# Recomputing the queries' convolution halo in the own heads of a hybrid decoder layer

### Which function is being tuned?

```python
def causal_conv(u, w, b):          # ML_CONV = 4 taps
    C = u.shape[-1]
    out = lax.conv_general_dilated(u, w[:, None, :].astype(u.dtype), window_strides=(1,), padding=((ML_CONV - 1, 0),), dimension_numbers=('NWC', 'WIO', 'NWC'), feature_group_count=C)
    return out + b.astype(u.dtype)

proj = h @ w_in                    # h (4, 2048, 2048), the normed and modulated input
...
qk = jax.nn.silu(causal_conv(ml_qk, conv_w, conv_b))
ml_q, ml_k = jnp.split(qk, 2, axis=-1)         # 8 heads of 128 each
...
hm = mlstm_chunkwise(q, k, v, i_pre, f_pre)    # carries a state over time
```

### What was edited?

The halo of the queries.

In the context stage the weights of the queries are no longer loaded (`w_head[hh, 0:2]` in place of `0:3`), and the matmul over the last three context positions and the copy into `qhalo` are gone. Instead those three columns of `hc` are kept in `hq`, times the flag that is zero for a sequence's first half. In each own head, after the first half of the query projection, sixteen matmuls of three columns on the weights already in place give the halo, and VectorE copies it in front of the queries (before, GpSimd copied it from `qhalo`). Places in memory behind the weight buffers stay the same.

```diff
--- before.py
+++ after.py
@@ -168,7 +168,7 @@
         csO = A.get(T, BF16)
         wgate = A.get(KC * 64, BF16, shape=[KC, 64])
         kss_pe = A.get(16, F32)
-        qhalo = A.get(H * 3, F32, shape=[H, 3])
+        hq = A.get(KC * 3, BF16, shape=[KC, 3])
         khalo = A.get(H * 3, F32, shape=[H, 3])
         carry = A.get(4, F32, parts=8)
         work_top = A.top
@@ -686,11 +686,11 @@
         def ctx_head_w_pool(g, hh):
             if hh >= 2:
                 g.wait_ge(*W("pe_mc", "w", hh - 2))
-            g.dma_start(out=ws_c[hh % 2], in_=w_head[hh, 0:3].rearrange("q p n -> p q n")).then_inc(*J("wh%d" % (hh % 2), hh))
+            g.dma_start(out=ws_c[hh % 2], in_=w_head[hh, 0:2].rearrange("q p n -> p q n")).then_inc(*J("wh%d" % (hh % 2), hh))
 
         def ctx_head_pe(pe, hh):
             P, AS, VS, p = "pe_mc", "a_mc", "v_mc", hp_c
-            wk, wv, wq = (ws_c[hh % 2][:, i, :].rearrange("p (k n) -> p k n", n=128) for i in range(3))
+            wk, wv = (ws_c[hh % 2][:, i, :].rearrange("p (k n) -> p k n", n=128) for i in range(2))
             pe.wait_ge(*W("wh%d" % (hh % 2), hh))
             for tg in range(2):
                 b = take(pe)
@@ -699,10 +699,6 @@
                 pe_bank["mc", "k", hh, tg] = b
                 if (hh, tg) == (7, 0):
                     norm_tr_pe(pe, "no", nxso, 7)
-            b = take(pe)
-            fm(pe, b, wq, 128, hc, T - 3, 3).then_inc(*I(P, "pq", hh))
-            emptied[b] = (VS, "qhalo", hh)
-            pe_bank["mc", "pq", hh] = b
             for tg in range(2):
                 b = take(pe)
                 fm(pe, b, wv, 128, hc, tg * 512, 512).then_inc(*I(P, "v", hh, tg))
@@ -741,7 +737,6 @@
                 scale_act(a, "no", nxo, nxso, 7)
             if hh:
                 a.wait_ge(*W(VS, "convk", hh - 1))
-                a.wait_ge(*W(VS, "qhalo", hh - 1))
             for tg in range(2):
                 a.wait_ge(*W(P, "k", hh, tg))
                 a.copy(p["kpre"][:, 3 + tg * 512:3 + (tg + 1) * 512], bank(pe_bank["mc", "k", hh, tg])).then_inc(*I(AS, "k", hh, tg))
@@ -784,9 +779,7 @@
                 v.wait_ge(*W(VS, "halo"))
             for _ in conv_dve(v, VS, p["kpre"], 8 + hh, p["acc"], "convk", hh):
                 pass
-            v.tensor_scalar(khalo[:, hh, :], p["kpre"][:, T:T + 3], flag, None, ALU.mult).then_inc(*I(VS))
-            v.wait_ge(*W(P, "pq", hh))
-            v.tensor_scalar(qhalo[:, hh, :], bank(pe_bank["mc", "pq", hh])[:, 0:3], flag, None, ALU.mult).then_inc(*I(VS, "qhalo", hh))
+            v.tensor_scalar(khalo[:, hh, :], p["kpre"][:, T:T + 3], flag, None, ALU.mult).then_inc(*I(VS, "khalo", hh))
             v.wait_ge(*W(P, "trk", hh))
             pb = bank(pe_bank["mc", "trk", hh], BF16)
             for c in range(8):
@@ -804,7 +797,8 @@
 
         A.top = work_top
         tab_c = gate_places(False)
-        ws_c = [A.get(3 * KC * 128, BF16, shape=[3, KC * 128]) for _ in range(2)]
+        ws_c = [A.get(2 * KC * 128, BF16, shape=[2, KC * 128]) for _ in range(2)]
+        A.top += 2 * KC * 256
         ctx_head_top = A.top
         kv_c = kv_places()
         kv_places2(kv_c)
@@ -983,6 +977,8 @@
         def ctx_dve(v):
             after(v, ("a_nc", "xs", 7), ("pe_nc", "tr", 7, 1), ("v_nc", "hT", 7, 1), ("a_rope", "end"))
             gate_dve(v, "gc", tab_c, False)
+            v.wait_ge(*W("v_ada", "mod", 15))
+            v.tensor_scalar(hq, hc[:, :, T - 3:T], flag, None, ALU.mult).then_inc(*I("v_ada", "hq"))
             later_row_dve(v, 8)
             kv_dve(v, "kc", kv_c, 0, 0, 1)
             later_dve(v, 9)
@@ -1148,8 +1144,7 @@
         CASTS = [4, 4, 3, 3, 3, 3, 3, 2]
 
         def halo_pool(g, hh):
-            g.tensor_copy(hp_o["kpre"][:, 0:3], khalo[:, hh, :]).then_inc(*I("g_mo"))
-            g.tensor_copy(hp_o["qpre"][:, 0:3], qhalo[:, hh, :]).then_inc(*I("g_mo", "halo", hh))
+            g.tensor_copy(hp_o["kpre"][:, 0:3], khalo[:, hh, :]).then_inc(*I("g_mo", "halo", hh))
 
         def heads_pool(g):
             after(g, *OWN_DONE)
@@ -1167,7 +1162,6 @@
                     experts_bf16_pool(g, first, CASTS[hh])
                 if hh + 1 < H:
                     g.wait_ge(*W("v_mo", "convk", hh))
-                    g.wait_ge(*W("v_mo", "convq", hh))
                     halo_pool(g, hh + 1)
                     head_w_pool(g, hh + 1, 3)
                 else:
@@ -1250,8 +1244,16 @@
                     if kc == KC - 1:
                         mm.then_inc(*I("pe_mo", k, hh, tg))
                         give_back(m_banks, b, ("a_mo", k, hh, tg))
-                    if kc % 4 == 3:
+                    if kc % 4 == 3 and (k, tg, kc) != ("q", 0, KC - 1):
                         yield
+                if (k, tg) == ("q", 0):
+                    b = bank_of(pe, m_banks)
+                    for kc in range(KC):
+                        mm = pe.matmul(bank(b)[:, 0:3], ws_o[i][:, kc, :], hq[:, kc, :], start=(kc == 0), stop=(kc == KC - 1))
+                    mm.then_inc(*I("pe_mo", "pq", hh))
+                    emptied[b] = ("v_mo", "qhalo", hh)
+                    pe_bank["mo", "pq", hh] = b
+                    yield
                 yield
             while True:
                 yield
@@ -1292,6 +1294,14 @@
                     if hh:
                         v.wait_ge(*W("v_mo", "QT", hh - 1))
                     yield from conv_dve(v, "v_mo", hp_o["kpre"], 8 + hh, hp_o["acc"], "convk", hh)
+                    yield
+                elif k == "q" and tg == 0:
+                    for _ in range(4):
+                        yield
+                    v.wait_ge(*W("pe_mo", "pq", hh))
+                    if hh:
+                        v.wait_ge(*W("v_mo", "convq", hh - 1))
+                    v.tensor_copy(hp_o["qpre"][:, 0:3], bank(pe_bank["mo", "pq", hh])[:, 0:3]).then_inc(*I("v_mo", "qhalo", hh))
                     yield
                 else:
                     for _ in range(5):
@@ -1369,7 +1379,7 @@
                 v.tensor_tensor(p["KT"], p["acc"], p["tmp"], ALU.mult).then_inc(*I(VS, "KT", hh))
                 yield
                 v.wait_ge(*W(AS, "q", hh, 1))
-                v.wait_ge(*W("g_mo", "halo", hh))
+                v.wait_ge(*W(VS, "qhalo", hh))
                 v.wait_ge(*W(VS, "KT", hh))
                 for _ in conv_dve(v, VS, p["qpre"], hh, p["acc"], "convq", hh):
                     pass
```

### What does the profiler show before the change?

How to read it: one execution, slowest core, us unless ns; L and a number is a source line. 1 busy time by engine, 2 the same in 40 slices (tenths; PEclk the granted TensorE clock), 3 DMA queues, 4 the chain that set the end, 5 groups by cost and what they waited for, 6 DMA issues and landing times.

```text
span 2991.6 us, 42171 instructions; the slowest of 8 cores (2952.2 to 2991.6 us)
## 1 busy us (share of the span) xinstructions
PE 2354.6 (79%) x15032; PEld 1382.4 (46%) x15032; DVE 1097.9 (37%) x1960; ACT 1044.7 (35%) x1819; POOL 465.7 (16%) x528
## 2 busy tenths in 40 slices
PE   1389977877877778598999958866889999796865
PEld 1235433333333333243444436644667676564643
DVE  3536651454655555421111662211213222221211
ACT  4134521565666666511010313212324332331321
POOL 1000000000000000000000012313232424132311
PEclk9577887877989998699999978988989999998988
DMA  9989997999998896889986678998989898999996
GB/s 223 168 153 182 182 142 122 116 123 122 126 120 118 121 122 87 109 118 144 152 118 112 203 196 207 191 221 183 204 190 223 192 230 194 173 169 175 158 173 114
DMA packets 97401, 476.99 MB, mean 159 GB/s; under 512 B 40408, under 2 KB 40664, under 8 KB 58992
## 3 DMA queue, kind: packets, MB, share of 16 engines
q0 software_dynamic: 84160, 429.05, 84.4%
q1 hardware_dynamic: 13040, 45.26, 5.8%
HBM read 880.89 MB, written 161.60 MB: 348 GB/s over the span
## 4 chain that ended last, share of the span: by engine, by line
DMA 40%; PE 36%; ACT 9%; issue 6%; DVE 6%; POOL 1%; another core or an unknown queue 1%; DVEq 0%; ACTq 0%; POOLq 0%; SPq 0%
DMA D_out<-big 22%; PE ps L467 14%; PE ps L1249 5%; DMA big<-D_w_ada 4%; PE ps L2228 4%; DMA big<-D_w_up_e 4%; DMA big<-D_w_pab 4%; PE ps L1834 4%; ACT big L2259 2%; DMA big<-D_xs,big 2%; DMA big<-D_x_ctx 1%; PE ps L1527 1%; PE ps L1530 1%; DMA big<-D_w_head 1%; PE ps L1546 1%
## 5 line engine op out<-in xcount | busy, mean ns | idle before, releaser
L2228 PE MATMUL ps<-big 128*128 128x256 bf16 x4992 | 599.2, 284 | 128.3 <-DVE big L2288 59.7
L467 PE MATMUL ps<-big 128*128 128x512 bf16 (+2 forms) x2752 | 622.3, 387 | 39.0 <-DMA big<-D_w_pab 23.9
L2228 PEld LDWEIGHTS ps<-big 128*128 128x128 bf16 x4992 | 503.5, 101 | 228.1 <-issue 148.0
L2259 ACT ACTIVATE big<-ps,big 128x256 bf16<-128x256 bf16 x624 | 288.4, 599 | 428.6 <-PE ps L2208 428.6
L467 PEld LDWEIGHTS ps<-big 128*128 128x128 bf16 (+1 forms) x2752 | 266.4, 101 | 368.5 <-issue 133.2
L2288 DVE SCALAR_TENSOR_TENSOR big<-ps,big 128x512 f32<-128x512 f32 x312 | 222.2, 747 | 342.3 <-DMA D_out<-big 251.9
L1249 PE MATMUL ps<-big 128*128 128x512 bf16 x1024 | 280.2, 413 | 22.8 <-DMA big<-D_w_head 22.0
L2242 PE MATMUL ps<-big 128*128 128x512 bf16 x1248 | 287.5, 386 | 10.5 <-ACT big L2259 6.4
L2281 DVE TENSOR_TENSOR big<-ps,big 128x512 bf16<-128x512 f32 x78 | 53.8, 692 | 559.1 <-PE ps L2228 444.9
L2162 POOL DMA_INDIRECT D_out<-big x78 | 125.2, 1605 | 641.8 <-DVE big L2288 450.8
L2242 PEld LDWEIGHTS ps<-big 128*128 128x128 bf16 x1248 | 120.9, 100 | 160.7 <-issue 33.5
(11 more groups left out here) (316 smaller groups left out, 2453.6 us busy)
## 6 DMA issues: line engine op xcount, KB each, us to landing
big<-D_w_down_e POOLq DMA_DIRECT2D x22, 2048.0 KB
big<-D_w_gate_e POOLq DMA_DIRECT2D x21, 2048.0 KB
big<-D_w_up_e POOLq DMA_DIRECT2D x21, 2048.0 KB
big<-D_w_ada POOLq DMA_DIRECT2D x14, 2048.0 KB, 28.1
D_bf_up<-D_w_up_e POOLq DMA_DIRECT2D x11, 2048.0 KB, 52.2
D_bf_gate<-D_w_gate_e POOLq DMA_DIRECT2D x11, 2048.0 KB, 70.8
big<-D_bf_up POOLq DMA_DIRECT2D x11, 2048.0 KB
big<-D_bf_gate POOLq DMA_DIRECT2D x11, 2048.0 KB
```

Source lines behind the costliest of these rows:

```text
L467: i = pe.matmul(bank(b)[0:m, 0:n], w[:, kc, m0:m0 + m], rhs[:, kc, t0:t0 + n], start=(kc == 0), stop=(kc == nk - 1))
L2228: i = pe.matmul(bank(b)[:, h * CAP:(h + 1) * CAP], w[:, kc, fc * 128:(fc + 1) * 128], xgT[s % 2][:, kc, :], start=(kc == 0), stop=(kc == K ...
L2259: i = a.activation(xgT[s % 2][:, kc, :], pb[:, c * CAP:(c + 1) * CAP], AF.Identity, bias=sh_m[:, kc:kc + 1], scale=gsc_m[:, kc:kc + 1])
```

### What were the times without the change?

| | |
|---|---|
| time, median of three runs | 3010.19 us (2989.04 to 3012.85) |
| the profiled execution's own time | 2993.18 us |
| its span on the slowest core | 2991.6 us (all cores: 2952.2 to 2991.6) |
| granted TensorE clock, by core | 0.877 to 0.896 |
| TensorE matmul busy | 2354.6 us (79%) |
| VectorE busy | 1097.9 us (37%) |
| ScalarE busy | 1044.7 us (35%) |
| chain that ended last, by share | DMA 40%, TensorE 36%, ScalarE 9%, issue 6%, VectorE 6% |

### What did the forecast say?

Context heads were taken as bound by full DMA with TensorE nearly always busy, own heads by a lockstep of TensorE, ScalarE and VectorE. Context -9 us plus own heads +8 gave about -1: 3008 us, from 2986 to 3028.

### Faster or slower?

The kernel now needs 0.65% less time.

| | before | changed |
|---|---|---|
| median of 20 runs, us | 3004.86 (2989.04 to 3045.39) | 2992.57 (2970.0 to 3119.8) |
| ratio to the kernel before | | 0.9935, 95% interval 0.9905 to 0.9964 |
| ratio in a second comparison, on another chip | | 0.9967, 0.9954 to 0.998 |
| read from HBM, one core | 880.89 MB | 872.50 MB |

The change makes the kernel faster by 0.3 to 0.65%, 10 to 19 us.

The account below looks back on a forecast made before the run.

Parts of the forecast that it names:

- What the context stage gives back: Context heads: with a third of each weight load and the narrow matmuls removed, the stage ends about 9 us earlier (6 to 14).
- the one wait of TensorE for head 7's weights: Context head 7: TensorE waits 8.3 us for its weights; the smaller load should land before it is wanted, saving up to 8.3 us.
- TensorE sets the pace: Context heads 2 to 5: TensorE, busy 23.4 of every 24 us, was said to set their pace, though DMA is full.
- The clock that the waits cost: Context head 7: it ran at a better clock after its pause, and without the pause may lose 3 us of that.
- The narrow matmuls of the context: Context heads: sixteen three-column matmuls per head go, 0.39 to 0.6 us each head, 3 to 5 us over eight heads.
- The own heads: Own heads: the added narrow matmuls and the wait for ScalarE's copy out of their bank cost about 8 us (3 to 16).
- the forecast 1.2 to 1.8: Own heads 1 to 7: ScalarE's copies end 1.2 to 1.8 us after the query projection's matmuls, so TensorE must wait there.
- The way to slower: Own heads: the new handover breaks the lockstep, each head loses 5 us instead of 1, and the time is 3036 us.

### Why was the prediction wrong?

**The main cause of the result** is the weight load of the context heads. With that load alone cut from three matrices to two, all else kept, the kernel was 19 us faster (ratio 0.9937); with the third matrix loaded again in the changed kernel and used by nothing, the gain was gone (1.0008). Against it stands the new halo in the own heads, which alone makes the kernel 9 us slower (1.0030). With the narrow matmuls taken out of the context heads as well, the smaller load gave 20.6 us. The sum, -20.6 + 9 = about -12 us, is close to what a second comparison of the whole change gave (0.9967, -10 us), and lies within the interval of the first (0.9935, -11 to -29 us).

**What the context stage gives back.** This is the step that failed. The prediction took 9 us (6 to 14) for it, of which 8.3 were the one wait of TensorE for head 7's weights; ahead of head 7, it said, TensorE sets the pace. That wait, and the 9 us, were right for core 3, from whose trace they were read: there the `w_ada` load behind the context heads started 9.3 us earlier. But core 3 ran the context heads at the lowest granted clock, 0.83 between 230 and 380 us, so that TensorE used its weights slowly. The other cores had 0.84 to 0.94, and all but core 2 had two to four waits; core 0 had three for the weights, 14.1 us in all, and two of those loads stood on its chain for 28 and 37 us. Its `w_ada` load started 20.4 us earlier after the change. The context part by itself is worth 20.6 us (14 to 28), twice the forecast. With that the net was -10 to -19 us where the forecast said -1, almost no change (its 3008 us was counted from 3010.19, the median of the three executions known then; over twenty it is 3004.86).

**The clock that the waits cost.** The prediction took the clock the other way round: head 7, it said, ran at a better clock after its pause, so 3 us were deducted for the pause that goes. There was no such loss. On core 3 head 7's last 48 wide matmuls took 10.37 us without the pause, all at the full clock. With the pause its first 16 had taken 5.24 us, 0.33 each in place of 0.22, as the granted clock was 0.50 from 371.4 to 381.6 us. On core 0 the three waits went with 17 us at the lower level, in which TensorE was busy for 11.7 us; half of that, about 6 us, is my estimate of what the clock cost there beside the waits themselves. With the smaller load one wait of 1.4 us was left and the clock stayed at 1.00 between 230 and 380 us: from the keys of head 0 to those of head 7 core 0 took 150 us in place of 170. With the third matrix loaded again and used by nothing, both were back, on this core 8.9 us of waits and a granted clock of 0.94 in place of 1.00.

**Why the bytes count for so much.** A context head reads 8.4 MB as f32 with three matrices (3 of 1 MiB each, 4 MiB of `w_ada`, 1 MiB of own rows), and 7.3 MB with two. These are bytes of HBM; the GB/s of the profile's rows count what was moved with f32 weights already halved to bf16 (over the whole kernel the change takes 8.4 MB off the reads from HBM and 4.2 MB off that count). At the full clock a head takes 21.24 us when nothing is late, which asks for 395 GB/s with three and 346 with two. In the traces the three-matrix stage couldn't keep that pace: core 0 needed 24.3 us per head before ((381.2 - 210.9) / 7, from the keys of head 0 to those of head 7), and 21.4 after: 345 and 343 GB/s. On a core at a clock of 0.81 a head takes 23.9 us, and there three matrices ask for 351 GB/s only: one wait, and less to gain. The Trainium skill, page HBM Reference, section Specifications (TRN2), gives about 358 GB/s for each core when both cores of a pair stream; an estimate from that page is 8.4 MB / 358 GB/s = 23.4 us per head, and the 24.3 us of core 0 agree with it within 4%.

**The narrow matmuls of the context.** The prediction counted 3 to 5 us for them. Taking them away beside the load gave some 2 us more (0.9931 against 0.9937), which the overlapping intervals can't tell from nothing. At the full clock TensorE waits in every context head for ScalarE's activation of the keys, 20.6 us over eight heads on core 0, so the heads follow each other every 21.2 us with them or without; at a clock of 0.81 it was 23.9 with and 23.5 without. With three matrices loaded the own heads began 3.0 us earlier without them (507.8 against 510.8 us), again with overlapping ratios (1.0008 and 1.0030). Their worth stays open between nothing and the forecast.

**The own heads.** The prediction had 8 us (3 to 16) for the narrow matmuls and the handover of a bank: the matmuls get the bank that the query projection has just filled, and TensorE must wait for ScalarE's copy out of it. This held in size, and the handover is the cause by the traces, but not only through the wait. Alone this part measured 9 us (5 to 13). The wait was 2.56 us per head on core 3 (17.9 us in seven heads), longer than the forecast 1.2 to 1.8; but TensorE had been waiting for ScalarE at that point already, and the step from one state update to the next grew from 6.11 to 7.56 us. Part of that growth is a term that the prediction didn't have: behind the wait the granted clock was 0.50 for 3.4 us, and before the change it stayed at 1.00 there. That the sum of a longer wait, a part hidden and a clock left out came to the forecast 8 is partly luck. With the matmuls moved to one of the attention's banks the wait and the fall of the clock were gone from the trace, the step took 6.11 us again, and the own heads took 743.6 us in place of 749.4; before the change they took 741.7 (means over the cores). The time of that kernel, ratio 0.9941 against 0.9967, points the same way with overlapping intervals. The Trainium skill, page PSUM — Partial Sum Buffer, section Summary: rules for kernel authors, has the rule to aim at a different bank while another engine reads PSUM. What following it saves here the trace shows: same matmuls, another bank, no 19.1 us of waiting on core 1.

**The way to slower** that was named, a broken lockstep with 5 us lost in each own head, did not come: the heads lost 0 to 3 us each.

### What carries over to other kernels?

Where a stage keeps DMA full while TensorE also looks busy all the time, read the waits on several cores before pricing a smaller load: here the cores with the lowest clock had one wait for data and the others two to four, so reading one of them priced it too low. Look at the granted clock behind each wait as well, as it is part of the price. Divide the bytes of one step by the step's time when nothing is late; if that is above the bandwidth that the stage shows (here 395 against some 345 GB/s), bytes taken out are time until it no longer is. When a small matmul is put behind a large one, look at which PSUM bank it will get: a bank from another pool kept the same work and took the wait away.

### What did the runs show of the hardware?

- The granted clock moves an own head between two lengths with the same instructions. Kernels without the handover mix heads of about 85.5 us (granted clock 0.920) and of 88.8 us (0.885). On the kernel before, core 1, the two were:

```profile
821.00:906.40 85.40, 66.20 (x375) 31.62 (x374) 50.78 (x86) 57.46 (x102) 5.30 (x11) 0.92 0.88 122
994.30:1083.30 89.00, 69.91 (x375) 32.77 (x374) 50.89 (x86) 57.06 (x103) 5.84 (x11) 0.88 0.81 117
```

  In kernels with the handover nearly all the later own heads are 88.6 to 88.9 us at a granted clock of 0.904. So the 1.45 us that the handover adds cost nothing in some heads and 3 us in others.
- Waits of TensorE went with falls of its clock. On core 0 before the change waits of 3.6, 4.3 and 6.2 us for weights stood beside 3.4, 6.8 and 6.8 us at 1.2 GHz; the 2.7 us wait for a bank was followed by 3.4 us at 1.2 GHz; the 1.10 us wait at the same place before the change by none. Where the wait was taken out, the clock stayed at 1.00.
- Cores of one execution differ in the clock of the context stage: 0.81 on two cores and 0.99 to 1.00 on the others in the kernel with two loads. Cores at 0.81 took 23.9 us per context head and gained nothing from the smaller load in that profile; in the changed kernel two cores at 0.82 to 0.83 began their own heads 7 us earlier than before. Why those cores get the lower clock wasn't tried.
